# Gathering whole token rows onto 64 partitions instead of half rows onto 128, in a mixture-of-experts layer

## The edit

A gathered row is now one whole token row of 1024 elements on one partition. Two consecutive blocks share a buffer, the even one on partitions 0 to 63, the odd one on 64 to 127. A block is transposed in eight pieces of 64 rows x 128 columns in place of four of 128 x 128. The indices are token numbers and need no second half.

```diff
-    h2_dram = nc.dram_tensor("h2_rows", (2 * T, D // 2), f32).ap()
+    h2_dram = nc.dram_tensor("h2_rows", (T, D), f32).ap()
...
-        x_rows = [m.take(D // 2) for _ in range(RING + 1)]
+        x_pair = [m.take(D) for _ in range(RING // 2 + 1)]
+        x_rows = [x_pair[i // 2][(i % 2) * SLOTS:(i % 2 + 1) * SLOTS, :] for i in range(RING + 1)]
...
-                pool.dma_start(h2_dram[2 * t * P:2 * (t + 1) * P, :].rearrange("(p h) n -> p (h n)", h=2), h2[t % 2]).then_inc(h2_stored[t % 2], 16)
+                pool.dma_start(h2_dram[t * P:(t + 1) * P, :], h2[t % 2]).then_inc(h2_stored[t % 2], 16)
...
-                pool.tensor_copy(id_cur[:, i:i + 1], ids[:, bass.ds(column, 1)]).then_inc(ready, 1)
+                pool.tensor_copy(id_cur[0:SLOTS, i:i + 1], ids[0:SLOTS, bass.ds(column, 1)]).then_inc(ready, 1)
                 await_count(ready, count)
                 pool.indirect_dma_start(x_rows[i], None, h2_dram,
-                                        bass.IndirectOffsetOnAxis(ap=id_cur[:, i:i + 1], axis=0),
-                                        bounds_check=2 * T - 1, oob_is_err=False).then_inc(rows_in[i], 16)
+                                        bass.IndirectOffsetOnAxis(ap=id_cur[0:SLOTS, i:i + 1], axis=0),
+                                        bounds_check=T - 1, oob_is_err=False).then_inc(rows_in[i], 16)
...
-            dve.tensor_scalar(ids_main, table[:, NE:2 * NE], 2.0, const("row_off"), ALU.mult, ALU.add).then_inc(ids_ready, 1)
+            dve.tensor_scalar(ids_main, table[:, NE:2 * NE], float(T), None, ALU.add).then_inc(ids_ready, 1)
...
-                link(dve.tensor_scalar(ids_sb[:, rest], yids_sb[:, rest], 1, None, ALU.logical_shift_right))
-                link(dve.tensor_scalar(ids_sb[:, rest], ids_sb[:, rest], 2.0, const("map_rows")[:, 1:2], ALU.mult, ALU.add))
+                dve.tensor_scalar(ids_sb[0:SLOTS, rest], yids_sb[0:SLOTS, rest], 1, None, ALU.logical_shift_right).then_inc(dve_chain, 1)
+                chain[0] += 1
+                dve.wait_ge(dve_chain, chain[0])
...
                 for c in chunks:
-                    last = nc.tensor.transpose(bank(b)[:, c * P:(c + 1) * P], x_rows[i][:, c * P:(c + 1) * P], ident)
+                    half = slice((i % 2) * SLOTS, (i % 2 + 1) * SLOTS)
+                    last = nc.tensor.transpose(bank(b)[:, c * SLOTS:(c + 1) * SLOTS],
+                                               x_rows[i][:, c * P:(c + 1) * P], ident[half, half])
...
-                                                x_eT[i][:, 2 * (c % 4) + c // 4, :], w[:, :, c, h * P:(h + 1) * P],
+                                                x_eT[i][:, c, :], w[:, :, c, h * P:(h + 1) * P],
...
-                rows_transpose(0, s % RING, range(DC // 2)).then_inc(xeT_psum, 1)
+                rows_transpose(0, s % RING, range(DC)).then_inc(xeT_psum, 1)
```

More of the change, by code:

```diff
@@ L54 @@
                ("pack", RING), ("before_g", NGRP * NGRP), ("map_rows", 2), ("eps", 1),
-               ("iota_slot", P), ("pair_off", 2 * NT), ("tok_off", NT), ("y_off", 1), ("row_off", 1)):
+               ("iota_slot", P), ("pair_off", 2 * NT), ("tok_off", NT), ("y_off", 1)):
     CONST[_n] = (_at, _w)
@@ L86, in constants @@
     put("y_off", 4 * T + np.arange(P)[:, None] // SLOTS)
-    put("row_off", 2 * T + np.arange(P)[:, None] // SLOTS)
     put("map_rows", np.arange(P)[:, None] // DD == np.arange(2)[None, :])
@@ L1781, in transpose_rows @@
                 await_count(rows_in[s % RING], 16 * (g + s // RING + 1))
-                rows_transpose(0, s % RING, range(DC // 2)).then_inc(xeT_psum, 1)
+                rows_transpose(0, s % RING, range(DC)).then_inc(xeT_psum, 1)
             def transpose_further(c):
                 await_count(rows_in[RING], 16 * (c + 1))
-                rows_transpose(6, RING, range(DC // 2)).then_inc(e_xeT_psum, 1)
+                rows_transpose(6, RING, range(DC)).then_inc(e_xeT_psum, 1)
             def down_before(k, g, s, done):
@@ L1841, in _ @@
             pe.wait_ge(rows_in[0], 16)
-            rows_transpose(0, 0, range(DC // 2)).then_inc(xeT_psum, 1)
+            rows_transpose(0, 0, range(DC)).then_inc(xeT_psum, 1)
             pe.wait_ge(counts_ready, 1)
```

## The computation

```python
y = (jax.nn.silu(t @ w_gate[e]) * (t @ w_up[e])) @ w_down[e]
out = out + gates[:, e:e + 1] * y
```

## Where the time went without the edit

| what | value |
|---|---|
| median of 3 runs | 792.54 us (788.32 to 792.64) |
| the profiled execution's own time | 792.64 us |
| its span in the trace | 790.9 us |
| mean granted TensorE clock | 0.976 |
| TensorE busy | 734.5 us (93%) |
| DVE, ACT, POOL busy | 296.9, 220.0, 202.2 us |
| DMA moved | 154.64 MB, mean 196 GB/s |

### Its profile

How to read it: one execution, slowest core, us unless ns; L and a number is a source line. 1 busy time by engine, 2 the same in 40 slices (tenths; PEclk the granted TensorE clock), 3 DMA queues, 4 the chain that set the end, 5 groups by cost and what they waited for, 6 DMA issues and landing times. The chain is left out here.

```text
span 790.9 us, 12092 instructions
## 1 busy us (share of the span) xinstructions
PE 734.5 (93%) x3874; PEld 407.8 (52%) x3875; DVE 296.9 (38%) x812; ACT 220.0 (28%) x595; POOL 202.2 (26%) x479
## 2 busy tenths in 40 slices
PE   8999999999888999998999983999997999999995
PEld 4555554444465666665455552545543554545532
DVE  2442211010278888881544562212211111211136
ACT  3543220110267766672211110111111111111123
POOL 1232422210024230232101134442332434342110
PEclk9999999999989999999999985999999999999999
DMA  9703002000230000000693148999999689999548
GB/s 339 273 0 107 0 1 106 1 0 1 94 125 1 2 1 1 2 2 0 285 425 142 54 165 317 400 414 418 414 416 413 246 293 413 419 414 402 223 177 316
DMA packets 36888, 154.64 MB, mean 196 GB/s; under 512 B 9653, under 2 KB 10805, under 8 KB 23905
## 3 DMA queue, kind: packets, MB, share of 16 engines
q1 hardware_dynamic: 28112, 136.50, 43.5%
q0 software_dynamic: 7648, 15.76, 5.3%
q10 hardware_dynamic: 1072, 1.70, 0.6%
HBM read 142.29 MB, written 20.03 MB: 205 GB/s over the span
## 5 line engine op out<-in xcount | busy, mean ns | idle before, releaser
L1497 PE MATMUL banks<-arena 128*128 128x512 f32 (+1 forms) x384 | 161.7, 573 | 3.2 <-issue 1.9
L1760 PE MATMUL banks<-arena 128*64 128x256 f32 x1280 | 149.5, 387 | 7.1 <-issue 4.4
L1760 PEld LDWEIGHTS banks<-arena 128*64 128x64 f32 x1280 | 94.2, 139 | 55.6 <-issue 12.3
L1497 PEld LDWEIGHTS banks<-arena 128*128 128x128 f32 x384 | 71.0, 190 | 79.6 <-issue 79.6
L1653 PE MATMUL banks<-arena 128*128 128x512 f32 x192 | 86.4, 598 | 1.1 <-DVE arena L1240 1.1
L1769 PE MATMUL banks<-arena 128*64 128x512 f32 x320 | 79.9, 610 | 1.2 <-ACT arena L1032 0.9
L1196 DVE TENSOR_REDUCE arena<-banks 128x1 f32<-128x512 f32 (+1 forms) x96 | 55.2, 599 | 50.6 <-PE banks L1569 43.2
L1399 DVE TENSOR_TENSOR arena<-arena,banks 128x128 f32<-128x128 f32 x40 | 11.6, 290 | 159.4 <-ACT arena L1024 150.5
L955 ACT ACTIVATE arena<-banks,arena 128x512 f32<-128x512 f32 (+1 forms) x96 | 58.3, 613 | 44.5 <-DVE arena L1199 21.9
L1653 PEld LDWEIGHTS banks<-arena 128*128 128x128 f32 x192 | 35.1, 190 | 38.8 <-issue 37.5
L1024 ACT ACTIVATE arena<-banks 128x128 f32<-128x128 f32 x40 | 11.1, 279 | 156.3 <-PE banks L1760 144.2
(11 more groups left out here) (202 smaller groups left out, 876.8 us busy)
## 6 DMA issues: line engine op xcount, KB each, us to landing
arena<-w_gate SPq DMA_DIRECT2D x32, 1024.0 KB
arena<-w_up SPq DMA_DIRECT2D x32, 1024.0 KB
arena<-w_down SPq DMA_DIRECT2D x32, 1024.0 KB
arena<-w_in SPq DMA_DIRECT2D x3, 2048.0 KB, 8.3
arena<-pair_rows SPq DMA_DIRECT2D x5, 1024.0 KB, 12.3
arena<-w_out SPq DMA_DIRECT2D x1, 4096.0 KB, 12.9
arena<-x SPq DMA_DIRECT2D x6, 512.0 KB, 11.0
h_rows<-arena POOLq DMA_DIRECT2D x6, 512.0 KB, 8.0
```

The costliest lines, as they stand in the source:

```text
L1497: last = nc.tensor.matmul(bank(mm % 2)[:, 0:GROUP_COLS[g]], xgT[:, t, c, :], w[:, c, :], start=(c == 0), stop=(c == DC - 1))
L1760: last = nc.tensor.matmul(bank(b)[h * SLOTS:(h + 1) * SLOTS, 0:2 * P].rearrange("p (g n) -> p g n", g=2), x_eT[i][:, 2 * (c % 4) + c // 4, ...
```

## Expected

The prediction took TensorE to bound the expert stage. Transposes +4 us, gathers -4 us and a vector operation -0.5 us were summed to about -1 us, giving 791.5 us, between 785 and 806.

## On the chip

Slower: a run takes 0.74% more time than it did.

The changed kernel takes 797.69 us (median of 6 runs, 794.49 to 799.86), the kernel before 792.59 us (median of 6, 788.32 to 794.16): ratio 1.0074, 95% interval 1.0047 to 1.0101. The profiled execution took 800.54 us, with a span of 798.8 us, 7.9 us over the 790.9 us of the one before.

What follows compares the result with a forecast made beforehand.

Steps and rivals of the forecast that it cites:

- TensorE is the bound; no wait for weights stands in its list.: Expert stage: TensorE bounds; its largest wait in 300 us is 16.5 us, in three places, for gathered rows, none for weights.
- Gathers of 64 pieces of 4 KB: half the packets to queue, 1 to 2 us less for each of three waits, -4 us.: Row gathers: 64 descriptors of 4 KB replace 128 of 2 KB, shortening TensorE's three waits for rows, -4 us.
- Eight short transposes at half the pitch: 0.1 us more a block, +4 us.: Block transposes on TensorE: eight with 64 moving columns take about 0.7 us, 0.1 us more for each of 40 blocks.
- The reason given for it: Transposes: a load hides behind the move before it, so moving columns set the pitch, 0.12 us for 128, 0.06 for 64.
- One vector operation less, -0.5 us.: Ahead of the first further block: one vector operation of 0.4 us goes away, giving -0.5 us.
- Every transpose keeps its 0.11 us, about 809 us.: Rival on block transposes: the 128-column load keeps each at 0.11 us, adding 17.6 us; slower by over 1% got 0.22.

## Review

### Why the prediction was wrong

The prediction forecast 791.5 us, 1 us less than before. The kernel took 797.69 us for 792.59, 5.1 us more (ratio 1.0074, interval 1.0047 to 1.0101). **The main cause: each gather writes its 64 rows to one half of the partitions, and that slows the stream of expert weights which runs at the same time.** From 500 to 600 us the DMA engines moved 342 and 364 GB/s in place of 412 and 416. With the 64 rows put on partitions 32 to 95 instead, in both halves, the rate was 413 and 410 GB/s and the kernel took 792.43 us, against 800.61 us for the same kernel with the rows in one half.

- **"TensorE is the bound; no wait for weights stands in its list."** True of the kernel before, but the prediction took it to hold after the change as well. TensorE started the experts near the end 6.3 us apart, and the weights were ahead of it by a margin that the prediction did not read: the waits of the queue that issues the weights for TensorE to free a slot, 69.5 us in sum before, were 9.4 us after. That margin hid the slow stream for over 200 us. In the last experts it was gone, and four waits for up weights, 5.5 us, made up nearly all of the 5.7 us lost in that stretch.
- **"Gathers of 64 pieces of 4 KB: half the packets to queue, 1 to 2 us less for each of three waits, -4 us."** This is the step that failed, in two ways. The packets were never 128: pieces of 2 KB travelled two to a packet of 4096 bytes, and the count of row packets from 500 to 740 us was 2822 before and 2843 after. TensorE's waits for rows came to 16.2 us for 16.5, and the two gathers at the middle of the stage took 8.5 and 6.9 us from issue to use, for 7.1 and 6.8 before. With the 4 KB rows put onto every second partition, where the stream kept its rate, the same two took 6.9 and 6.5 us, so the gain was 0.2 to 0.3 us and not 1 to 2. And the prediction asked of a gather only when its own rows land, not what it does to the transfers beside it, a term that it put at nothing without a reason. The cost of the change lies there: weight packets took 359 ns for 323 in the mean, and 21.8% of them were over 400 ns for 3.0%.
- **"Eight short transposes at half the pitch: 0.1 us more a block, +4 us."** The size was near, a little high: a block's eight transposes took 0.71 us where four had taken 0.65 to 0.66, so 0.05 us a block and 2 us in all. With this work put into the kernel before, its time did not change measurably (791.53 us for 791.16, ratio 0.9999, interval 0.998 to 1.0017). The reason given for it does not follow, though, so the near size was in part luck. The router's products with 36 moving columns and the transposes with 128 both came at about 0.1 us each; that speaks for a pitch that does not depend on the moving columns. The change also halved the rows of the loaded operand, from 128 to 64, and no run tells which of the two halvings brought the pitch down.
- **"One vector operation less, -0.5 us."** The one wait of TensorE that this operation lengthened went from 1.50 to 1.05 us, as said.
- **"Every transpose keeps its 0.11 us, about 809 us."** The one way to the slower side that was named did not occur: it would have made a block's eight transposes some 1.1 us long, and they took 0.71 us. With half of the transposes left out of the changed kernel the time was 798.44 us, no less than with all of them. The slower result came by a way that the prediction had not named.

The predicted terms, +4, -4 and -0.5, make -0.5 us where the prediction wrote "about -1". Read from the traces they were +2, -0.3 and -0.5, and the term that was left out, the waits for weights, was +5.5: 6.7 us of the 7.9 us by which the two profiled executions differ. The medians differ by 5.1 us.

The Trainium skill bears on the cause. In "SBUF — State Buffer", section "Door 1: The DMA port swizzle (why [64,N] ≈ [32,N])", it says that partitions 0 to 63 are reached through 8 of the 16 DMA ports and 64 to 127 through the other 8, while all 128 reach the 16; by its port table, 32 to 95 reach all 16 too. The runs agree with the boundary at 64: rows on 32 to 95 left the weight packets at 324 ns, rows on 0 to 63 and 64 to 127 in turn put them at 355 ns. By the Trainium skill's "DMA: Bandwidth & Descriptors", section "Back-pressure in remote DMA", a saturated port holds back the DMA engines that write to it, and with them their other queues. The section speaks of transfers between cores; the runs here show the slower packets of a local stream, but no record names the port or the engine. That the hold-up occurs at the ports is therefore argued and not shown; that it depends on whether the rows lie in one half or in both is shown.

Why the loss was not larger: the DMA engines moved 11 to 17% less in each of the stretches of 50 us in which they had no pause before (500 to 600 and 650 to 700 us), and the lead of the weights over TensorE paid for most of that. A kernel without such a lead would have paid more; here that is an inference from the waits, not a run.

### What to carry to other kernels

A small transfer that writes to partitions 0 to 63 only, or to 64 to 127 only, can slow a large stream beside it, as here, even if the two halves are used in turn. If a tile has 64 rows, laying half of them in each half of the partitions kept the stream at full rate here. Before a change touches DMA, read how much lead the stream has over the engine that it feeds, from its queue's waits for that engine. A loss of rate may show only where that lead ends: here the rate was down from 500 us on, and TensorE first waited for weights at 726 us.

### What the runs showed of the hardware

- With gathers of 64 rows of 4 KB (at most 256 KB each, 40 of them) beside the weight stream, the DMA engines of the changed kernel moved 353 GB/s in the mean over 500 to 600 us, when the rows of a gather lay in one half of the partitions. They moved 413 and 410 GB/s in the two halves of that time when the rows lay on partitions 32 to 95, and 414 in the mean with half rows on all 128. The DMA share read 1.01 to 1.02 in each case: a slow packet counts as busy for as long as it takes, and only the GB/s tells.
- Gathers of 128 pieces of 2 KB onto 128 partitions and gathers of 64 pieces of 4 KB made as many packets of 4096 bytes (2822 and 2843 row packets, scatters included, from 500 to 740 us). The issue on GpSimd took 1044 ns for the first and 977 ns for the second.
- Eight transposes of 64 x 128 passed in 0.71 us and four of 128 x 128 in 0.65 to 0.66 us. The pitch fell although each still loads 128 columns; moving columns and loaded rows were both halved, and no run parts the two.
- With a buffer to each block and the rows still in one half, TensorE waited 1.92 us for weights near the end, and the gate and up product behind that wait took 5.36 us in place of 3.67, at a granted clock of 0.76. In the changed kernel four waits of 1.11 to 1.62 us were each followed by a product of 3.67 us, at a granted clock of 1.00.
